# A decoder layer on eight cores: attention as one stream across the key/value heads, bank readers ahead of it

**Trace summary.** One profiled execution on the slowest core, in us unless ns is written; L12 is line 12 of the kernel. 1 busy time (PEld: TensorE's weight loads), 2 busy tenths in 40 slices (PEclk: granted clock), 3 DMA queues, 4 the chain that ended last, 5 costly groups with the idle time before them and its releaser, 6 DMA issues.

```text
span 2389.2 us, 32636 instructions; the slowest of 8 cores (2379.7 to 2389.2 us)
## 1 busy us (share of the span) xinstructions
PE 2279.5 (95%) x11680; PEld 1080.6 (45%) x11680; DVE 1329.1 (56%) x1742; ACT 806.7 (34%) x1170; POOL 171.9 (7%) x317
## 2 busy tenths in 40 slices
PE   4999998999999999999998999989999999999998
PEld 4534444555544444444445444434444444444443
DVE  7565666688855365111685665678886441111167
ACT  3345466666621123110000646566554111000100
POOL 1000000000000000111000000000000000100100
PEclk9999999999999999999999999999999999999999
DMA  8343332344479977766874433334445895654573
GB/s 223 63 83 73 72 70 53 68 77 70 75 176 220 232 165 134 122 111 118 242 201 90 86 70 69 63 62 75 72 79 106 216 233 97 115 90 78 87 222 124
DMA packets 93506, 279.65 MB, mean 117 GB/s; under 512 B 29332, under 2 KB 40340, under 8 KB 80916
## 3 DMA queue, kind: packets, MB, share of 16 engines
q0 software_dynamic: 44928, 160.45, 40.1%
q1 hardware_dynamic: 48132, 116.59, 14.7%
q10 hardware_dynamic: 288, 0.52, 0.1%
HBM read 388.65 MB, written 37.75 MB: 178 GB/s over the span
## 4 chain that ended last, share of the span: by engine, by line
PE 87%; DVE 5%; issue 2%; ACT 2%; DMA 2%; SPq 1%; DVEq 0%; ACTq 0%; POOL 0%; POOLq 0%
PE ps L700 53%; PE ps L717 17%; PE ps L748 9%; PE ps L823 2%; PE ps L804 1%; DMA s_all<-x 1%; PE ps L808 1%; PE ps L729 1%; SPq L1428 1%; PE ps L780 1%; DVE s_all L1198 1%; ACT s_all L887 1%; DVE s_all L1075 1%; PE ps L787 0%; DVE s_all L999 0%
## 5 line engine op out<-in xcount | busy, mean ns | idle before, releaser
L700 PE MATMUL ps<-s_all 128*128 128x512 bf16 (+2 forms) x6560 | 1406.0, 374 | 34.3 <-DVE s_all L1075 31.5
L700 PEld LDWEIGHTS ps<-s_all 128*128 128x128 bf16 x6560 | 640.2, 99 | 764.5 <-issue 80.3
L717 PE MATMUL ps<-s_all 128*128 128x512 bf16 x2048 | 450.9, 381 | 0.0
L1252 DVE SCALAR_TENSOR_TENSOR s_all<-s_all,ps 128x512 f32<-128x512 f32 x128 | 87.5, 686 | 533.5 <-PE ps L717 532.8
L968 ACT ACTIVATE s_all<-ps,s_all 128x512 f32<-128x512 f32 x128 | 87.7, 687 | 712.7 <-PE ps L700 706.6
L717 PEld LDWEIGHTS ps<-s_all 128*128 128x128 bf16 x2048 | 201.0, 98 | 241.9 <-issue 4.0
L748 PE MATMUL ps<-s_all 128*128 128x512 bf16 x1024 | 221.3, 379 | 3.8 <-DVE s_all L1260 3.8
L1348 POOL DMA_DIRECT2D s_all<-w_in x196 | 106.7, 545 | 1486.1 <-PE ps L700 1441.5
L887 ACT ACTIVATE s_all<-ps 128x1024 bf16<-128x1024 f32 x128 | 123.7, 1018 | 191.7 <-PE ps L780 191.6
L748 PEld LDWEIGHTS ps<-s_all 128*128 128x128 bf16 x1024 | 100.0, 98 | 125.1 <-issue 4.8
L1198 DVE SCALAR_TENSOR_TENSOR s_all<-s_all 128x1040 f32<-128x1040 f32 (+1 forms) x96 | 124.1, 1293 | 10.3
(11 more groups left out here) (113 smaller groups left out, 1691.4 us busy)
## 6 DMA issues: line engine op xcount, KB each, us to landing
s_all<-w_in POOLq DMA_DIRECT2D x196, 512.0 KB, 5.1
s_all<-x SPq DMA_DIRECT2D x32, 1024.0 KB, 8.7
s_all<-w_attn_out POOLq DMA_DIRECT2D x32, 512.0 KB, 6.0
s_all<-w_rnn_out POOLq DMA_DIRECT2D x32, 512.0 KB, 6.4
r_s<-s_all SPq DMA_DIRECT2D x16, 1024.0 KB, 6.2
s_all<-w_o POOLq DMA_DIRECT2D x32, 512.0 KB, 9.4
s_all<-r_s SPq DMA_DIRECT2D x16, 1024.0 KB, 6.6
out<-s_all SPq DMA_DIRECT2D x15, 1024.0 KB, 4.3
```

The source lines that it names most:

```text
L700: mm = e.matmul(bank[:, 0:n], lhsT=wt[:, kc, :], rhs=HT[ps][:, kc, cs:cs + n], start=kc == 0, stop=kc == 15)
L717: mm = e.matmul(bank, lhsT=wt[:, kc, :], rhs=src[:, kc, 512 * h:512 * h + 512], start=kc == 0, stop=kc == 15)
L1252: e.scalar_tensor_tensor(out=d, in0=d, scalar=1.0, in1=BK[plan.bank[key]], op0=ALU.add, op1=ALU.mult).then_inc(dve_y.sem, dve_y.step(key))
```

**Old kernel.**

- time, median of 3 runs: 2391.55 us (2389.67 to 2391.88)
- the profiled execution's own time: 2390.71 us
- its span on the slowest core (all cores 2379.7 to 2389.2): 2389.2 us
- TensorE (PE) busy: 2279.5 us, 95% of the span
- VectorE (DVE) busy: 1329.1 us, 56%
- ScalarE (ACT) busy: 806.7 us, 34%
- mean granted TensorE clock, slowest core: 0.984
- share of the chain that ended last: PE / DVE / ACT: 87% / 5% / 2%

**Computes.**

```python
def hybrid_layer(h, ...):                    # h: (8, 16 meta + 2048, 2048), layer-normed
    z = h @ w_in + b_in                      # 12800 columns
    xr, gr, q, k, v, ga, mg = jnp.split(z, ...)
    # A: causal conv of width 4 -> RG-LRU (block-diagonal gates, scan) -> SiLU gate
    hr = rg_lru(causal_depthwise_conv(xr, conv_w, conv_b), ...)
    y_a = (hr * jax.nn.silu(gr)) @ w_rnn_out
    # B: rotary, 32 query heads on 4 kv heads, window 128, sinks, 16 meta tokens
    q, k = rope(q), rope(k)
    o = sliding_window_sink_attention(q, k, v, sinks)
    y_b = (o * jax.nn.silu(ga)) @ w_attn_out
    g = jax.nn.sigmoid(mg)
    mixed = g[..., :2048] * y_a + g[..., 2048:] * y_b
    return layer_norm(DEEPNORM_ALPHA * h + mixed @ w_o + b_o, ln_g, ln_b)
```

**Change tried.**

- **Banks.** A projection takes, of the banks in its pool, the one used longest ago; before, they took turns. The pool is wider where no scores are open.
- **Readers first.** The rotary step becomes three parts: the products of the first bank, those of the second, and the two sums. Each bank's products stand right behind its projection, ahead of the items of `pump`; so do the first step of `ga` and the step that takes `xr` out of its bank.
- **One stream.** The items of the four kv heads are one list of 33 pairs, put down at a set pace (1.2 items a projection, 1.35 or 1.45 once fewer than 30 are left), and drained once a pass.
- **Last heads gated at the end.** For kv head 3, as for 0, heads are written plain, and `ga` tiles 12 to 15, now last, multiply into them; before, heads 1 to 3 multiplied into a gate that was ready.
- **Convolutions.** Those of the first two tiles become five parts each, laid between the last `ga` tiles.
- **Turns and waits.** The transposes of the second embedding come one `y` tile later; the output projection waits for the merged tile that each matmul reads, before for the last one; the first gates wait for what they overwrite, one by one. Some buffers move.

```diff
...
         self.last_group = {}
         self.nth = {}
         self.zpool = [0, 1, 2]
-        self.zc = self.sc = self.wc = self.mc = 0
+        self.used = [0] * 8
+        self.clock = 0
+        self.sc = self.wc = 0
...
     def add(self, *step):
         self.steps.append(step)
 
+    def use(self, b):
+        self.clock += 1
+        self.used[b] = self.clock
+
     def z(self, key, tile=None):
-        self.zc += 1
-        self.bank[key] = self.zpool[self.zc % len(self.zpool)]
+        b = min(self.zpool, key=lambda i: self.used[i])
+        self.use(b)
+        self.bank[key] = b
         if tile is not None:
             self.last_group[tile] = key
         self.add("z", key, tile)
 
     def s(self, key):
         self.sc += 1
-        self.bank[key] = 3 + self.sc % 3
+        b = 3 + self.sc % 3
+        self.use(b)
+        self.bank[key] = b
...
         self.number("move", key)
         self.add("move", key)
 
-    def rope(self, *key):
-        self.number("rope", key)
-        self.add("rope", key)
-        self.move(key)
+    def rope(self, key, part):
+        if part == 0:
+            self.number("rope", key)
+        self.add("rope", key, part)
+        if part == 2:
+            self.move(key)
 
     def one(self, ps):
         items = []
-        pace = [0.0, 1.0]
+        pace = [0.0]
 
         def item():
             if items:
...
                 item()
 
         def pump():
-            pace[0] += pace[1]
+            pace[0] += (1.35, 1.45)[ps] if len(items) < 30 else 1.2
             while pace[0] >= 1.0:
                 pace[0] -= 1.0
                 item()
...
         def q_chunk(kh, p, c):
             for a in range(2):
                 self.z((ps, "q", kh, p, c, a), (ps, "q", kh, p, a))
+                self.rope((ps, "q", kh, p, c), a)
+                ga_step()
                 pump()
-            self.rope(ps, "q", kh, p, c)
+            self.rope((ps, "q", kh, p, c), 2)
 
         def k_chunk(c):
             for a in range(2):
                 self.z((ps, "k", c, a), (ps, "k", a))
-                pump()
-            self.rope(ps, "k", c)
+                self.rope((ps, "k", c), a)
+            self.rope((ps, "k", c), 2)
 
-        def early(kh, n):
-            if n < 8:
-                self.add("scores", (ps, kh, n))
-            if n > 0:
-                self.add("weighted", (ps, kh, n - 1))
-
-        def later(kh, n):
-            if n < 8:
-                self.add("mask", (ps, kh, n))
-            if n > 0:
-                self.add("heads", (ps, kh, n - 1))
-
-        def attention(kh, groups, lead=0.0):
-            for n in range(9):
-                items.append(lambda n=n: early(kh, n))
-                items.append(lambda n=n: later(kh, n))
-            pace[1] = 18.0 / (groups - lead)
-            pace[0] = -lead * pace[1]
+        def early(t):
+            self.zpool = [0, 1]
+            if t < 32:
+                self.add("scores", (ps, t // 8, t % 8))
+            if t > 0:
+                self.add("weighted", (ps, (t - 1) // 8, (t - 1) % 8))
+
+        def later(t):
+            if t < 32:
+                self.add("mask", (ps, t // 8, t % 8))
+            if t > 0:
+                self.add("heads", (ps, (t - 1) // 8, (t - 1) % 8))
 
         waiting = [[], []]
 
...
                 self.add("silu1", key)
                 waiting[0] = [key]
 
-        def ga_tile(j):
+        def ga_tile(j, pieces=()):
             tile = (ps, "ga", j)
             self.w(tile)
             for c in range(2):
                 key = (ps, "ga", j, c)
                 self.z(key, tile)
-                pump()
                 self.number("ga", key)
                 ga_step(key)
+                pump()
+                if pieces:
+                    conv(*pieces.pop(0))
 
         def xr_chunks(ft):
             self.add("halo", (ps, ft))
...
             def one(c):
                 key = (ps, "xr", ft, c)
                 self.z(key, tile)
+                self.add("xr", key)
+                ga_step()
                 pump()
-                self.add("xr", key)
             return [lambda c=c: one(c) for c in range(len(CHUNKS_M[ps]))]
 
         def xr_tile(ft):
             for f in xr_chunks(ft):
                 f()
 
-        def conv(ft):
-            self.add("conv", (ps, ft))
+        def conv(ft, *parts):
+            for part in parts or range(5):
+                self.add("conv", (ps, ft), part)
 
         def gates(nb, between):
             k, exps = 0, []
...
                     self.add("emb_consts", ps)
                     self.add("x_again", (ps, "e", 0))
                     self.add("x_again", (ps, "e", 1))
-                if 11 <= s <= 18:
-                    self.add("emb_turn", s - 11)
                 if 10 <= s <= 17:
                     self.add("emb", s - 10)
                     if s - 8 < 8:
...
             if w0 <= s < w0 + 8:
                 self.add("wo", (ps, (s - w0) // 4, (s - w0) % 4))
 
-        self.zpool = [0, 1, 2]
+        def turn(step):
+            if ps == 0 and 13 <= step <= 20:
+                self.add("emb_turn", step - 13)
+
+        self.zpool = [0, 1, 2, 6, 7] if ps == 0 else [0, 1, 2, 3, 4, 5, 6, 7]
         if ps == 0:
             self.add("start", 0)
             self.add("stats", 0)
...
                     q_chunk(0, 0, 0)
                 if bi == 7:
                     k_chunk(1)
+            self.zpool = [0, 1, 2, 3, 4, 5, 6, 7]
             v_block(7)
             v_block(8)
             self.add("consts", 0)
...
             self.add("carry", 1)
             self.add("values", 1)
 
-        self.zpool = [0, 1]
-        for kh in range(3):
-            attention(kh, (16.0, 16.0, 14.0)[kh], (3.0, 0.0, 0.0)[kh])
-            q_tiles(kh + 1, 0)
-            q_chunk(kh + 1, 0, 0)
-            q_chunk(kh + 1, 0, 1)
-            ga_tile(4 * kh + 4)
-            ga_tile(4 * kh + 5)
-            ga_step()
-            q_tiles(kh + 1, 1)
-            q_chunk(kh + 1, 1, 0)
-            q_chunk(kh + 1, 1, 1)
-            ga_tile(4 * kh + 6)
-            if kh < 2:
-                ga_tile(4 * kh + 7)
-            ga_step()
-            ga_step()
-            drain()
-
-        attention(3, 13.5)
+        self.zpool = [0, 1, 6, 7]
+        for t in range(33):
+            items.append(lambda t=t: early(t))
+            items.append(lambda t=t: later(t))
+        pace[0] = -3.6
+        for kh in range(1, 4):
+            q_tiles(kh, 0)
+            q_chunk(kh, 0, 0)
+            q_chunk(kh, 0, 1)
+            if kh < 3:
+                ga_tile(4 * kh)
+            q_tiles(kh, 1)
+            q_chunk(kh, 1, 0)
+            q_chunk(kh, 1, 1)
+            for j in range(4 * kh + 1, 4 * kh + 4) if kh < 3 else range(4):
+                ga_tile(j)
         self.add("wg", (ps, 0))
-        ga_tile(15)
+        xr_tile(0)
+        xr_tile(1)
+        pieces = [(ft, part) for ft in range(2) for part in range(5)]
+        for j in range(12, 16):
+            ga_tile(j, pieces)
+        while pieces:
+            conv(*pieces.pop(0))
+        drain()
         ga_step()
         ga_step()
-        ga_tile(0)
-        ga_step()
-        xr_tile(0)
-        ga_step()
-        xr_tile(1)
-        conv(0)
-        conv(1)
-        for j in range(1, 4):
-            ga_tile(j)
-        ga_step()
-        ga_step()
-        drain()
 
         self.zpool = [0, 1, 2, 6, 7]
         for nb in range(7):
...
                         f()
             side(2 * c)
             y_tile(1, c)
+            turn(2 * c)
             side(2 * c + 1)
             y_tile(0, c)
+            turn(2 * c + 1)
 
         self.zpool = [0, 1, 2, 3, 4, 5, 6, 7]
...
                         mm = e.matmul(bank[:, 0:n], lhsT=wt[:, kc, :], rhs=HT[ps][:, kc, cs:cs + n], start=kc == 0, stop=kc == 15)
                     mm.then_inc(pe_z.sem, pe_z.step(key))
                     if kind in ("q", "k"):
-                        freed[b] = [(dve_rope, key[:-1] + (1 + 2 * key[-1],))]
+                        freed[b] = [(dve_rope, key + ("sin",))]
                     else:
                         freed[b] = [{"ga": (dve_silu, key + (1,)), "gr": (dve_gr, key + (2,))}.get(kind, (act_z, key))]
...
                     wait_weights(w, tile)
                     take(b)
                     if which:
-                        w.wait_ge(dve_head, (ps, 3, 7, 2))
-                        w.wait_ge(dve_silu, (ps, "ga", 3, 1, 4))
+                        w.wait_ge(dve_silu, (ps, "ga", 15, 1, 4))
                     else:
                         w.wait_ge(dve_gr, (ps, "gr", 15, 1, 2))
...
                 else:
                     tb, cg = key[2:]
                     wo = wo01[:, cg] if cg < 2 else wo23[ps][:, cg - 2]
-                    w.wait_ge(dve_y, (ps, "mx", 15, 1))
                     take(b)
                     for kc in range(16):
+                        w.wait_ge(dve_y, (ps, "mx", kc, tb // 4))
                         if kc % 4 == 0:
```

(96 more changed lines are left out.)

**Outcome.** Faster: a run takes 0.93% less time than it did.

The changed kernel takes 2368.81 us in the median against 2391.72 us before, 22.9 us less; the ratio is 0.9907, with a 95% interval of 0.9884 to 0.9929, so it is about 0.9% faster. The profiled execution took 2368.64 us, its span is 2367.1 us on the slowest core, and the mean granted clock of that core 0.988 (before 0.984).

What follows compares the result with a forecast made beforehand. TensorE bounds the kernel, short of work for moments in attention, not saturated. Terms 25 + 6 + 18 + 6 + 3 = 58 us, less 5 for new waits, give 2339 us, range 2312 to 2374.

Steps and rivals of the forecast that it cites:

- The rotary wait: In attention, projections wait 31.5 us for a bank that rotary operations read late; four fifths removed, 25 us.
- The masks: In attention, weighted sums wait 11.9 us for masks; half of that wait goes, 6 us.
- new waits: In the stream, with VectorE's fuller tail, these may give some gain back; 5 us taken off.
- way to the other side: Two-item turns leave no matmuls between mask and weighted sum: 18 waits cost 72 us, near 2405 us; slower given 0.07.
- The clock: In the attention stretches, granted clock follows idle time; two thirds of 27 us of slower matmuls return, 18 us.
- The smaller terms: Later turns between 850 and 950 us save about 6 us; output projection's wait for the last merged tile, 3 us.
- the first term: The rotary wait of projections in attention: four fifths of 31.5 us removed, 25 us.
- The convolutions: In pieces they move VectorE work, 1.29 us an operation, off TensorE's path; nothing counted for them.

**Why the prediction was wrong in size.**

The prediction was 2339 us, a gain of some 52 us; the direction held, and the gain was 22.9 us. (Attention stage means here the stretch from a pass's first scores to its first gate of the recurrent branch; a turn is what is put down behind one projection.)

**The main cause.** The change put the reader of each projection's bank (the operations that take its result out of PSUM) ahead of the attention items, masks and normalized heads among them, in VectorE's queue. This took away the 31.5 us that projections waited for the rotary step, as forecast, but in turns with two items it put the mask behind a reader that must wait for the projection's end, and TensorE, which had only a few score matmuls left, waited for the mask: 38.1 us in 16 waits, 11.9 us in 3 before. With the mask alone moved ahead of the reader in those turns the kernel took 2339.7 us against 2368.8, with no mask wait left; with the heads moved too, 2318.0 us, and no wait for masks, heads or readers was left. So having a reader ahead of these items in 17 turns cost 51 us, more than twice what the whole change gained: 38.1 us as waits, and about 14 us, by an estimate from the granted clock of the two attention stages (0.97 of 280 us and 0.98 of 276 us, 1.00 with the items first), as slower matmuls.

**The rotary wait: right.** Four fifths of 31.5 us was forecast to go, 25 us; all of it went. But some 11 us of the 31.5 lay outside the attention stages, before them in both passes (4.9 us in pass 0; 5.1 us, the longest, and 1.2 us in pass 1). In the changed kernel with the readers of q and of the attention gate put back behind the items, rotary waits of 14.6 us came back, and the kernel took 2340.2 us. That is near the forecast of 2339, but without the very part that the forecast counted on for 25 us, so the nearness is luck.

**The masks: the step that failed.** The prediction took half of the mask wait as gone, 6 us, and set 5 us aside for new waits; the mask wait grew by 26.2 us. It named the right way to the other side, a mask and its weighted sum in one turn with no matmuls between, at 4.0 us a time. The number of waits came near (18 expected, 16 found, at 2.4 us each), but this stood in the forecast as a way to be wrong and not as a term, and the reason given was incomplete: the kernel before had 18 such turns and hardly waited in them, since there the mask stood ahead of the reader and ran while the projection did. What the forecast did not ask is what the moved reader would stand in front of in VectorE's queue. The 3 mask waits before had other causes, which the trace shows: in two of them, 10.0 of the 11.9 us, two convolutions of 6 us each (three multiply-adds and three other operations) stood ahead of one mask; the third, 1.9 us, came behind a step of the attention gate that had waited 4.8 us for ScalarE. These are the last lines before the longest of them, 5.3 us: L1198 the multiply-adds, L1207 the copy that ends a convolution, L1136 the mask, L804 the weighted sum:

```profile
390.16 4.11 DVE L1198 SCALAR_TENSOR_TENSOR s_all<-s_all 128x1040 f32<-128x1040 f32 x3
...
394.37 0.70 DVE L1207 CAST s_all<-s_all 128x1040 bf16<-128x1040 f32 x1
394.99 1.29 DVE L1136 TENSOR_TENSOR s_all<-s_all 128x1024 bf16<-128x1024 bf16 x2
...
396.53 0.64 PE L804 MATMUL ps<-s_all 128*64 128x512 bf16 x2 [5.30 <-DVE s_all L1136]
```

The Trainium skill, PSUM — Partial Sum Buffer, section "Engine vs sequencer instructions", says that the queues of VectorE and ScalarE are strictly first in, first out. The changed kernel's trace agrees: a mask whose numbers were ready at 205.3 us started at 209.77, right behind the rotary reader, for which VectorE had stood idle 1.96 us.

**The clock: forecast 18 us, almost nothing came in attention.** The forecast let the clock follow the idle time, but the idle time of the attention did not fall: waits for the rotary step and for masks were 32 us in the two stages before, and those for masks alone were 38 us after. Its granted clock stayed at 0.97 in pass 0 and went from 0.97 to 0.98 in pass 1. With the mask moved ahead it was 1.00 in both, though 17.5 us of waits, none over 1.8 us, remained.

**The smaller terms: too small.** The later turns and the finer waits were taken as 9 us; alone on the kernel before they gave about 13 us (8 to 18), and the merge of pass 0 is 13 us shorter in the changed kernel. The waits there were 6.8 us; the granted clock, 0.99 before and 1.00 after, gave part of the rest. Besides, pass 0 reaches its first scores 6 us earlier, and the output and first projections of pass 1 take 153 us in place of 162. Most of that is counted already: 10 us are rotary waits (4.9 and 5.1 us), which belong to the first term, and 2.0 us for the last merged tile are in the 162 too. What the wider choice of banks gave by itself is not shown.

**The convolutions: not free.** They were counted as nothing. In pieces between the last gate tiles, they no longer hold up a mask, but the first gates of the recurrent branch now wait for the copy that ends them, 9.2 us in 2 waits.

**The sum by waits**, of those that changed by 2 us or more between the two traces: rotary −31.5, masks +26.2, gates for the convolution's copy +9.2, gates for ScalarE −4.6, embedding turns −6.8, output −3.0, banks held by the output's readers −2.0: −12.5 us. The lines of before that are shown nowhere else (L832 are the turns, L823 the gates, L1301 the output's readers):

```profile
PE ps L832 <- DVE s_all L1293: 6.8, 4, 1.9
PE ps L823 <- ACT s_all L929: 5.3, 3, 2.5
...
PE ps L700 <- DVE s_all L1301: 2.0, 1, 2.0
```

The mean clock, 0.984 to 0.988, is about 0.4% of 2389 us, some 10 us, most of it outside the attention. Together that comes close to the 22.1 us by which the span fell. The part for the clock is an estimate from the two means, and 4.2 us of gaps of at most 0.3 us each, for which the changed kernel's trace names no wait, are left out.

No run has the stream without readers first ahead of attention, the one stream or the wider choice of banks alone, or the convolutions whole in the changed kernel. What these parts gave is therefore read from the traces only.

**What to carry to other kernels.**

On an engine that works through its queue in order, an instruction that waits for work still running holds up everything behind it: put what is ready ahead of it, above all when the busiest engine needs that next. Before an order is changed to end one wait, look for what the moved instruction will stand in front of; here readers behind the items cost 14.6 us of waits for readers, readers ahead of them 38.1 us of waits for masks, and a choice turn by turn cost neither. A stage's own length before and after tells more than the total: this change was faster by 22.9 us while the stage it was about became slower by 13.

**What was not expected of the hardware.**

Most of the mask waits of the changed kernel cost TensorE its clock as well, and their length alone does not say which. The waits that end at 160.6 us (2.43 us long) and 211.3 us (2.78 us) were followed by matmuls at half clock, 0.53 from 162.4 to 164.0 us and 0.50 from 212.8 to 215.0. In all, nine of the ten waits of 2.4 to 3.1 us were followed by a stretch at 0.50 to 0.55. The tenth, 2.43 us long and ending at 324.9 us, was not, and neither were the six of 1.8 to 1.9 us. But in the kernel before, a wait of 1.89 us that ends at 366.3 us was followed by 0.50. First the stretch after the wait that ends at 160.6 us, then that after the one at 324.9:

```profile
162.40:164.00 1.60, 1.60 (x7) 0.59 (x6) 0.00 (x0) 0.63 (x1) 0.00 (x0) 0.53 0.99 209
...
326.40:328.40 2.00, 2.00 (x11) 0.93 (x10) 0.93 (x2) 0.62 (x1) 0.00 (x0) 1.00 1.04 202
```

With only the masks moved ahead of the reader, 16 waits of at most 1.8 us, 17.5 us in all, left the granted clock of both attention stages at 1.00. Against the changed kernel's 38.1 us of mask waits that is 20.6 us less of waits, and the two stages became 34 us shorter.
